# A hybrid decoder trunk: the position bias summed over its buckets on TensorE and brought back through memory

## The chip, the cores and the metric

The kernel runs on one NeuronCore of a Trainium2 chip. Its engines work side by side and meet at semaphores: TensorE (PE) multiplies matrices into PSUM, VectorE (DVE) and ScalarE (ACT) work elementwise, GpSimd (POOL) does a few small reductions here, and SyncE (SP) issues most DMAs; ACT can issue DMAs too, from its own queue. The metric is the device time of one execution in microseconds (us).

## The reference

Two layers over 256 tokens of width 1024. Each layer mixes tokens (differential attention and latent attention side by side) and then channels (a dense feed-forward in layer 0, eight experts of which each token takes two in layer 1). Every sub-layer is scaled and shifted by a vector that is computed from a condition `c`. The part that matters here is the bias of the differential attention: it depends on the distance of query and key, through 32 buckets, and is the same for both layers.

```
def rel_bucket(dist):
    n = jnp.maximum(dist, 0)
    nf = jnp.maximum(n, 1).astype(jnp.float32)
    large = MAX_EXACT + (jnp.log(nf / MAX_EXACT) / math.log(MAX_DISTANCE / MAX_EXACT)
                         * (N_BUCKETS - MAX_EXACT)).astype(jnp.int32)
    large = jnp.minimum(large, N_BUCKETS - 1)
    return jnp.where(n < MAX_EXACT, n, large)
...
for i in range(s // Q_BLOCK):
    q0, q1 = i * Q_BLOCK, (i + 1) * Q_BLOCK
    dist = positions[:, q0:q1, None] - positions[:, None, :q1]
    bias = jnp.transpose(rel_bias[rel_bucket(dist)], (0, 3, 1, 2)).astype(jnp.float32)
    logits = jnp.einsum('bqhmd,bkhmd->bhmqk', qb, kp).astype(jnp.float32) * scale + bias[:, :, None]
    logits = jnp.where(causal, logits, -jnp.inf)
...
mod = cond @ w_ada[l] + b_ada[l]
sh_a, sc_a, gt_a, sh_f, sc_f, gt_f = jnp.split(mod[:, None, :], ADA_CHUNKS, axis=-1)
h = rms_norm(x, g_attn[l]) * (1.0 + sc_a) + sh_a
x = x + (1.0 + gt_a) * token_mixer(h, ...)
```

## The kernel before

Every engine has a program written out by hand, one block of code per engine; the order of the statements in a block is the order of the engine's work, and semaphores carry the rest. All weights come as units of up to 128 x 2048 fp32 (1 MB) that SP loads into eleven slots (`raw`); the load of unit n waits until PE has finished unit n - 11. The order of units is `static_units`: eight "ada" units first (the condition's matrix for the first batch of shifts and scales), then ten units of the input projection, two for each of the groups `mq`, `mkv`, `dq`, `dk`, `dv`, then `uq` and `ukv`, then more ada units, which PE works off inside attention.

An ada unit is used as it lands (`ada_unit`: four matmuls of 32 columns by 512). Any other unit is split first: ACT rounds each half to fp32r (`act_hi`, into one of three `w_hi` slots), DVE takes the rest (`dve_lo`), and PE multiplies three products (`products`, L1271 to L1273). The activations are split in the same way: PE transposes them (`fill`), ACT evacuates with scale and shift (`evac_split`), DVE splits (`split_fill` into TH and TL).

The front of layer 0 runs so. SP loads `cols`, `consts`, the positions, `rb` (the bucket table, broadcast), `lam_rows` (the lambda vectors, broadcast) and `x`, then the units. ACT issues two gate rows, squares `x`; POOL makes the reciprocal root; DVE normalises `x` into `xn`. PE works the eight ada units off as they land, ACT copies their sum out (`ada_partials`), PE combines it (`ada_combine`), and DVE adds the offsets (`ada_take`, the `mod` of L903). Only then can ACT evacuate `h` and the projections begin.

The bias is a sum of steps: it begins with bucket 0, and for each of 31 thresholds DVE compares the distances with the threshold (`far`, L882) and adds the step of the table to the four heads, one update a head (L885). Every update passes over 384 keys (128 of the first query tile, 256 of the second). Buckets are spread over the front of DVE's program by `bias_more`: ten bucket steps of four heads ahead of `ada_take`, one behind each weight unit of the projections, the rest for heads 0 and 1 ahead of the rotation (`rope`), and the rest for heads 2 and 3 one in each step of attention. That gives 21 steps of four heads and 20 of two.

Attention has sixteen steps; in step s PE makes the scores of s (L1358), transposes the probabilities of s - 2 (L1371), multiplies the values of s - 3 (L1387) and works ada units off (two in steps 0 and 1, one in 2 to 5, none in 6 to 9, two in 10 and 11). In steps 7 to 9 it also combines an ada batch (L1297, L1301), whose `mod` and gates DVE takes (L903, L910) behind its bias step.

## Time and profile before

| what | value |
|---|---|
| median of three runs | 1493.85 us (1492.93 to 1494.84) |
| profiled execution, its own time | 1490.63 us |
| its span, first to last instruction | 1488.8 us |
| PE busy | 1363.4 us, 92% |
| DVE busy | 1121.9 us, 75% |
| ACT busy | 889.7 us, 60% |
| mean granted clock of PE | 0.947 |

The page shows that PE is busy nine tenths of the time or more from the dense stage on, and less in the first sixth of the span, which is layer 0's front and attention. Busy shares there say little by themselves: the chain of waits has to be followed by stretches, with the idle time in front of an instruction and what ended it. The profiled execution lies 3.2 us below the median of the runs.

### The profile page before, as it was taken

What the parts mean: (1) busy time and instruction counts of PE and PEld (TensorE: products, weight loads), DVE (VectorE), ACT (ScalarE), POOL (GpSimd) and SP (SyncE); (2) the same over time, 40 slices, a digit from 0 to 9 for tenths busy, and PEclk for the clock granted to TensorE, in tenths of its full rate; (3) what the DMA queues carried; (4) which work ended last, traced back from release to release, by engine and by line L of the source; (5) the groups of instructions that cost most, each with busy time, mean ns of one, the idle gap of its engine ahead of it and who ended that gap; (6) DMA issues with size and microseconds to landing.
All of it is one profiled execution on the core that took longest, in us unless ns stands there. A gap on an engine that the chain in (4) does not pass through costs nothing.

```text
span 1488.8 us, 20312 instructions
## 1 busy us (share of the span) xinstructions
PE 1363.4 (92%) x6604; PEld 1072.4 (72%) x6604; DVE 1121.9 (75%) x1560; ACT 889.7 (60%) x1355; POOL 18.7 (1%) x29
## 2 busy tenths in 40 slices
PE   3688987999997989859999999999999999999995
PEld 0666675777776767748878878788788787887883
DVE  6897764444445436578899899898998998998987
ACT  1544444333334546457777777777777777777774
POOL 0010000000000000000000000000000000000000
PEclk9898888999998987879999999999999999999997
DMA  9844543585852544209999899898998998998980
GB/s 361 309 170 169 232 193 127 198 319 211 332 173 97 213 157 174 85 31 347 335 359 343 338 347 355 336 341 337 357 343 339 343 355 339 337 364 328 348 307 28
DMA packets 57052, 401.14 MB, mean 269 GB/s; under 512 B 6448, under 2 KB 6832, under 8 KB 9776
## 3 DMA queue, kind: packets, MB, share of 16 engines
q1 hardware_dynamic: 56720, 399.52, 71.5%
q10 hardware_dynamic: 288, 1.05, 0.2%
q8 instruction: 26, 0.43, 0.1%
q14 instruction: 18, 0.15, 0.0%
HBM read 399.49 MB, written 1.05 MB: 269 GB/s over the span
## 4 chain that ended last, share of the span: by engine, by line
PE 74%; DVE 5%; issue 3%; ACT 2%; DVEq 0%; POOL 0%; ACTq 0%; POOLq 0%
PE bank L1271 22%; PE bank L1272 22%; PE bank L1273 21%; PE bank L1286 2%; PE bank L1483 2%; PE bank L1567 1%; DVE w_lo L450 1%; PE bank L1309 1%; PE bank L1358 1%; PE bank L1387 1%; ACT w_hi L444 1%; PE bank L1579 1%; PE bank L1580 1%; PE bank L1371 0%; ACT h L600 0%
## 5 line engine op out<-in xcount | busy, mean ns | idle before, releaser
L450 DVE TENSOR_TENSOR w_lo<-raw,w_hi 128x1024 fp32r<-128x1024 f32 (+2 forms) x666 | 769.2, 1207 | 115.5 <-ACT w_hi L444 115.3
L444 ACT ACTIVATE w_hi<-raw 128x1024 fp32r<-128x1024 f32 (+2 forms) x666 | 653.2, 1041 | 76.6 <-PE bank L1273 74.7
L1271 PE MATMUL bank<-w_hi,xg_hi 128*128 128x512 f32 x704 | 286.7, 407 | 4.1 <-DVE xg_lo L1212 4.1
L1272 PE MATMUL bank<-w_lo,xg_hi 128*128 128x512 f32 x704 | 279.6, 397 | 0.0
L1273 PE MATMUL bank<-w_hi,xg_lo 128*128 128x512 f32 x704 | 279.0, 396 | 0.0
L1271 PE MATMUL bank<-w_hi,TH 128*128 128x512 f32 (+2 forms) x440 | 171.5, 390 | 6.5 <-DVE w_lo L450 4.3
L1272 PE MATMUL bank<-w_lo,TH 128*128 128x512 f32 (+2 forms) x440 | 167.9, 382 | 0.0
L1273 PE MATMUL bank<-w_hi,TL 128*128 128x512 f32 (+2 forms) x440 | 167.7, 381 | 0.0
L1271 PEld LDWEIGHTS bank<-w_hi,xg_hi 128*128 128x128 f32 x704 | 132.9, 189 | 32.6 <-issue 4.3
L1273 PEld LDWEIGHTS bank<-w_hi,xg_lo 128*128 128x128 f32 x704 | 132.7, 189 | 31.8
L1272 PEld LDWEIGHTS bank<-w_lo,xg_hi 128*128 128x128 f32 x704 | 133.1, 189 | 28.0
L1271 PE MATMUL bank<-w_hi,expert_aT 128*128 128x512 f32 x352 | 140.3, 399 | 3.4 <-DVE expert_aT L1122 3.4
L1272 PE MATMUL bank<-w_lo,expert_aT 128*128 128x512 f32 x352 | 139.3, 396 | 0.0
L1273 PE MATMUL bank<-w_hi,expert_aT 128*128 128x512 f32 x352 | 139.1, 395 | 0.0
L728 ACT ACTIVATE expert_aT<-bank 128x256 fp32r<-128x256 f32 x88 | 33.9, 385 | 131.3 <-PE bank L1483 131.3
L1271 PEld LDWEIGHTS bank<-w_hi,TH 128*128 128x128 f32 x440 | 84.9, 193 | 30.8 <-issue 11.8
L722 ACT ACTIVATE silu<-bank 128x256 f32<-128x256 f32 x110 | 41.3, 386 | 93.9 <-PE bank L1273 93.9
L1273 PEld LDWEIGHTS bank<-w_hi,TL 128*128 128x128 f32 x440 | 84.5, 192 | 14.4
L1272 PEld LDWEIGHTS bank<-w_lo,TH 128*128 128x128 f32 x440 | 85.0, 193 | 13.1
L1271 PEld LDWEIGHTS bank<-w_hi,expert_aT 128*128 128x128 f32 x352 | 66.1, 188 | 22.4 <-issue 6.9
L1273 PEld LDWEIGHTS bank<-w_hi,expert_aT 128*128 128x128 f32 x352 | 66.1, 188 | 15.9
L1272 PEld LDWEIGHTS bank<-w_lo,expert_aT 128*128 128x128 f32 x352 | 66.1, 188 | 15.3
(232 smaller groups left out, 1283.3 us busy)
## 6 DMA issues: line engine op xcount, KB each, us to landing
raw<-in_w_moe SPq DMA_DIRECT2D x266, 1024.0 KB, 4.8
raw<-in_w_static SPq DMA_DIRECT2D x103, 1024.0 KB, 5.0
raw<-in_w_static SPq DMA_DIRECT2D x8, 576.0 KB, 4.5
raw<-in_w_static SPq DMA_DIRECT2D x4, 768.0 KB, 16.9
x<-in_x SPq DMA_DIRECT2D x1, 1024.0 KB, 8.8
out<-xn SPq DMA_DIRECT2D x2, 512.0 KB, 2.7
gate_a<-in_b_ada ACTq DMA_DIRECT2D x1, 512.0 KB, 8.6
gate_f<-in_b_ada ACTq DMA_DIRECT2D x1, 512.0 KB, 11.9
```

The source lines that it names most:

```text
L444: nc.scalar.activation(w_hi[:, u.hi_slot, hs], raw[:, u.slot, cs], ACT.Copy).then_inc(hi_ready, 1)
L450: nc.vector.tensor_tensor(w_lo[:, u.slot, cs], raw[:, u.slot, cs], w_hi[:, u.hi_slot, hs].bitcast(F32), ALU.subtract).then_inc(lo_ready, 1)
L722: nc.scalar.activation(silu[:, t, :], b[:, 0:FB], ACT.Silu).then_inc(silu_done, 1)
L728: nc.scalar.activation(aT[tiles][0][:, j % 2, 0:w], b[:, 0:w], ACT.Copy).then_inc(aT_hi_ready, 1)
L1271: nc.tensor.matmul(dst, hi, wh, start=first, stop=False)
L1272: nc.tensor.matmul(dst, hi, wl, start=False, stop=False)
L1273: return nc.tensor.matmul(dst, lo, wh, start=False, stop=last)
L1286: ins = nc.tensor.matmul(ADA[32 * g:32 * g + 32, :], cond_rep[:, k, :], raw[:, u.slot, g * NB:(g + 1) * NB], start=(k == 0), stop=(k == AD ...
L1309: ins = nc.tensor.transpose(bank[4 + f % 3][0:rows, i * P:(i + 1) * P], src, ident)
L1358: ins = nc.tensor.matmul(dst, q_[:, hh * SEQ + t * P:hh * SEQ + (t + 1) * P], k_[:, hh * SEQ:hh * SEQ + n], start=True, stop=True)
L1387: ins = nc.tensor.matmul(bank[5 + s % 2][:, hh * dvw:(hh + 1) * dvw], pT[s % 2][:, i * P:(i + 1) * P], v[:, k, h * dvw:(h + 1) * dvw], sta ...
L1483: ins = nc.tensor.transpose(b[:, i * P:(i + 1) * P], act_f[:, t, c * P:(c + 1) * P], ident)
```

## The change

The bias leaves DVE's hands as a sum. In a layout with (bucket, query mod 4) on the 128 partitions, DVE compares key positions with "query position minus threshold" (`reach`), 2048 numbers a round, six rounds (four for the second query tile, two for the first), into bf16 tiles `reached`. PE multiplies each with the bucket steps, cut into three bf16 parts (`step_w`), twelve matmuls of 32 columns by 512 a round, which sums over buckets; ACT copies each round from PSUM. The result has the wrong layout, so ACT writes it to memory with eight DMAs (`bias_scr`) and, behind `h`, reads it back with two into `bias`, where DVE adds the mask once, in the projections.

Other things move with it. SP's first loads lose `rb` and `lam_rows`; `lam_rows` now stands behind the eight ada units, and `consts` behind the positions. ACT's gate rows and the exponential of lambda move from the start to behind `h`. On PE a round stands behind each of the first six ada units, and three of the four `h` transposes behind unit 6. Weight units 0 and 1 are split ahead of and amid the splits of `h`, no longer after all of them. The two-head bias steps and `bias_more` are gone.

```diff
-BIAS_FRONT = 10
-BIAS_AT_UNIT = 1
-BIAS_IN_STEP = 1
-BIAS_SPLIT = 21
+BIAS_ROUNDS = [(1, i) for i in range(4)] + [(0, i) for i in range(2)]
...
+        bias_scr = [nc.dram_tensor(f"bias_scr{t}", (4, 8, 16, P * (t + 1)), F32).ap() for t in range(TILES)]
...
             sp.dma_start(cols[:], cols_in).then_inc(cols_loaded, 16)
-            sp.dma_start(consts[:], consts_in).then_inc(small_loaded, 16)
             sp.dma_start(pos_i[:], pos_cols).then_inc(small_loaded, 16)
             sp.dma_start(posk_i[:], pos_in.broadcast_to([P, SEQ])).then_inc(small_loaded, 16)
-            sp.dma_start(rb[:].rearrange("p b h -> p (b h)"),
-                         rel_bias.rearrange("(o b) h -> o (b h)", o=1).broadcast_to([P, BUCKETS * DIFF_HEADS])).then_inc(small_loaded, 16)
-            sp.dma_start(lam_rows[:].rearrange("p l a d -> p (l a d)"),
...
+            sp.dma_start(consts[:], consts_in).then_inc(small_loaded, 16)
             sp.dma_start(x[:], x_in.rearrange("o (t p) n -> p (o t) n", p=P)).then_inc(x_loaded, 16)
...
+                    for r, (t, i) in enumerate(BIAS_ROUNDS):
+                        act.wait_ge(bias_summed, r + 1)
+                        nc.scalar.activation(bias_e[:, r, :], bank[r % 4], ACT.Copy).then_inc(bias_evac, 1)
+                        if r in (3, 5):
+                            act.wait_ge(bias_evac, r + 1)
+                            rounds = bias_e[:, 0:4, :] if t == 1 else bias_e[:, 4:6, :]
+                            for c in range(4):
+                                act.dma_start(bias_scr[t][c].rearrange("i r k -> r i k"),
+                                              rounds[32 * c:32 * c + 16, :, :].rearrange("p i (a k) -> p (i a) k", k=P * (t + 1))).then_inc(bias_out, 16)
                     ada_partials(0, 0)
...
+                if l == 0:
+                    act_hi(act, split_unit(0))
                 evac_h("h", l)
                 if l == 0:
-                    for h in range(3):
-                        act_hi(act, split_unit(h))
+                    act.wait_ge(bias_out, 16 * 8)
+                    for t in range(TILES):
+                        act.dma_start(bias[:, :, P * t:P * (2 * t + 1)], bias_scr[t].rearrange("c i (q h) k -> (c i q) h k", h=DIFF_HEADS)).then_inc(bias_in, 16)
+                    act.dma_start(gate_a[:], b_ada[0:1, 2 * D:3 * D].broadcast_to([P, D])).then_inc(gate_a_row, 16)
+                    act.dma_start(gate_f[:], b_ada[0:1, 5 * D:6 * D].broadcast_to([P, D])).then_inc(gate_f_row, 16)
+                    act_hi(act, split_unit(2))
+                    act.wait_ge(lam_summed, 4)
+                    nc.scalar.activation(lam_exp[:], lam_sum[:], ACT.Exp).then_inc(lam_exped, 1)
...
+            def bias_round(r):
+
+                t, i = BIAS_ROUNDS[r]
+                n, k = 2 * (2 - t), P * (t + 1)
+                shape = [P, 4, n, k]
+                nc.vector.tensor_tensor(reached[r][:].rearrange("p c (a k) -> p c a k", k=k),
+                                        posk[:, 0:k].unsqueeze(1).unsqueeze(1).to_broadcast(shape),
+                                        reach[:, t, :, n * i:n * (i + 1)].unsqueeze(3).to_broadcast(shape), ALU.is_le).then_inc(bias_reached, 1)
...
                     for i in (3, 4):
                         dve_lo(dve, split_unit(h0 + 2 * gi + i))
-                        bias_more(BIAS_AT_UNIT)
+                    if (l, gi) == (0, 1):
+                        lambda_scales()
+                    if (l, gi) == (0, 3):
+                        dve.wait_ge(bias_in, 16 * TILES)
+                        link(nc.vector.tensor_tensor(bias[:], bias[:], const("mask").unsqueeze(1).to_broadcast([P, DIFF_HEADS, 384]), ALU.add))
...
+            def bias_sums(r):
+
+                pe.wait_ge(bias_reached, r + 1)
+                if r >= 4:
+                    pe.wait_ge(bias_evac, r - 3)
+                for part in range(3):
+                    for c in range(4):
+                        ins = nc.tensor.matmul(bank[r % 4][32 * c:32 * c + 32, :], step_w[:, part, :], reached[r][:, c, :],
+                                               start=(part == 0), stop=(part == 2), tile_position=(0, 32 * c))
+                ins.then_inc(bias_summed, 1)
...
             for k in range(ADA_UNITS):
                 ada_unit(0, 0, k)
+                if k < len(BIAS_ROUNDS):
+                    bias_sums(k)
+                if k == 6:
+                    pe.wait_ge(xn_ready, rms[("h", 0)] + 1)
+                    fill_tokens("h", 0, lambda t, c: xn[:, t, c * P:(c + 1) * P], range(6))
             ada_combine(0, 0, "cols")
```

On ACT, from the copy of the ada sum to the first evacuation of the projections, the kernel before has this (`ada_p` is the ada sum, `w_hi` 128x768 are units 0 and 1, 128x576 units 2 and 3, in halves):

```order
L592 ACTIVATE ada_p<-bank 128x512 [waits unit_done]
L600 ACTIVATE h_66<-bank,mod,mod_a 128x256 [waits filled,mod_ready]
...
L600 ACTIVATE h_66<-bank,mod,mod_a 128x256 [waits split_t,filled]
L600 ACTIVATE h_66<-bank,mod,mod_a 128x256
L444 ACTIVATE w_hi<-raw 128x768 [waits raw_loaded8]
...
L444 ACTIVATE w_hi<-raw 128x768 [waits raw_loaded9]
...
L444 ACTIVATE w_hi<-raw 128x576 [waits raw_loaded10]
```

The same stretch of ACT's program in the changed kernel:

```order
L673 DMA bias_scr<-bias_e 16x8x128 [waits bias_evac]
L673 DMA bias_scr<-bias_e 16x8x128 x3
L590 ACTIVATE ada_p<-bank 128x512 [waits unit_done]
L448 ACTIVATE w_hi<-raw 128x768 [waits raw_loaded8]
...
L598 ACTIVATE h_66<-bank,mod,mod_a 128x256 [waits filled,mod_ready]
...
L448 ACTIVATE w_hi<-raw 128x768 [waits raw_loaded9]
...
L685 DMA bias<-bias_scr 128x4x128 [waits bias_out]
L685 DMA bias<-bias_scr 128x4x256
L686 DMA gate_a<-in_b_ada 128x1024
L687 DMA gate_f<-in_b_ada 128x1024
L448 ACTIVATE w_hi<-raw 128x576 [waits raw_loaded10]
```

Units 0 and 1 moved up, ahead of and amid `h`; unit 2 now stands behind the wait for `bias_out` and four DMA issues, and four of the eight writes stand ahead of the ada sum's copy.

On DVE, from the normalisation of `x` to the first splits, the kernel before has (`far` and `bias` are one bucket step, `mod` is `ada_take`):

```order
L921 TENSOR_SCALAR xn<-x,rstd 128x1024
L882 TENSOR_SCALAR far_106<-dist 128x384 [waits bias_started]
L885 SCALAR_TENSOR_TENSOR bias<-far_106,rb_step,bias 128x384 [waits dve_step]
...
L903 TENSOR_TENSOR mod<-bank,cols 128x4x4 [waits ada_comb]
L915 SCALAR_TENSOR_TENSOR mod_a<-mod,cols 128x8 [waits ada_used]
L931 CAST TH<-h_66 128x512 [waits evacuated]
L933 TENSOR_TENSOR TL<-h_66,TH 128x512 [waits split_t]
```

In the changed kernel there stands:

```order
L928 TENSOR_SCALAR xn<-x,rstd 128x1024
L867 TENSOR_TENSOR reached_108<-posk,reach 128x2048
...
L867 TENSOR_TENSOR reached_112<-posk,reach 128x2048
L910 TENSOR_TENSOR mod<-bank,cols 128x4x4 [waits ada_comb]
L922 SCALAR_TENSOR_TENSOR mod_a<-mod,cols 128x8 [waits ada_used]
L454 TENSOR_TENSOR w_lo<-raw,w_hi 128x768 [waits hi_ready] x2
L938 CAST TH<-h_66 128x512 [waits evacuated]
L940 TENSOR_TENSOR TL<-h_66,TH 128x512 [waits split_t]
```

Ten bucket steps of five instructions each gave way to five rounds of one, and the low part of weight unit 0 moved ahead of the splits of `h`.

## Rows read from the trace of the kernel before

**Rows 1.** Busy time by stretch: us, PE, PEld, DVE, ACT, POOL, clock, DMA, GB/s

```profile
52.40:102.20 49.80, 49.78 (x242) 44.10 (x243) 44.41 (x72) 23.06 (x38) 4.78 (x3) 0.95 0.58 208
102.20:112.70 10.50, 3.73 (x27) 3.29 (x25) 7.92 (x15) 6.31 (x12) 0.00 (x0) 0.79 0.29 101
...
138.90:159.20 20.30, 20.30 (x150) 12.21 (x150) 18.87 (x50) 10.57 (x36) 0.00 (x0) 1.00 0.92 370
159.20:177.40 18.20, 15.30 (x58) 9.31 (x57) 10.86 (x29) 6.03 (x27) 0.00 (x0) 0.62 0.12 50
```

**Rows 2.** DVE groups by form, first 180 us: busy us, mean ns

```profile
L885 DVE SCALAR_TENSOR_TENSOR bias<-far,rb_step,bias 128x384 f32<-128x384 bf16 x124 | 69.3, 615 | 1.5
L450 DVE TENSOR_TENSOR w_lo<-raw,w_hi 128x1024 fp32r<-128x1024 f32 x14 | 16.5, 1222 | 4.5 <-ACT w_hi L444 4.5
```

**Rows 3.** Timeline of the front: start, us, instruction, [idle before it, releaser]

```profile
9.78 0.17 DVE L830 CAST posq<-pos_i 128x2 f32<-128x2 int32 x1 [6.50 <-DMA lam_rows<-in_diff_lambda]
...
16.23 0.18 DVE L862 TENSOR_SCALAR ang<-ang 128x32 f32<-128x32 f32 x1
...
20.07 1.42 DVE L921 TENSOR_SCALAR xn<-x,rstd 128x1024 f32<-128x1024 f32 x2 [2.62 <-POOL rstd L551]
...
32.29 1.50 PE L1286 MATMUL bank<-raw,cond_rep 128*32 128x512 f32 x8 [0.52 <-DMA raw<-in_w_static]
...
34.77 1.06 PE L1286 MATMUL bank<-raw,cond_rep 128*32 128x512 f32 x8 [0.98 <-DMA raw<-in_w_static]
...
36.55 1.06 PE L1297 MATMUL bank<-consts,ada_p 128*128 128x4 f32 x8 [0.72 <-ACT ada_p L592]
...
45.51 0.18 DVE L903 TENSOR_TENSOR mod<-bank,cols 128x16 f32<-128x16 f32 x1
...
52.42 0.69 PE L1271 MATMUL bank<-w_hi,TH 128*128 128x384 f32 x1 [4.31 <-DVE w_lo L450]
...
63.02 0.29 PE L1271 MATMUL bank<-w_hi,TH 128*128 128x288 f32 x1
```

**Rows 4.** DMA issues by line: count, KB each, median us from issue to landing

```profile
x<-in_x SPq DMA_DIRECT2D x1, 1024.0 KB, 8.8
gate_a<-in_b_ada ACTq DMA_DIRECT2D x1, 512.0 KB, 8.6
gate_f<-in_b_ada ACTq DMA_DIRECT2D x1, 512.0 KB, 11.9
...
posk_i<-in_positions SPq DMA_DIRECT2D x1, 128.0 KB, 3.4
```

**Rows 5.** Timeline of the DMA issues: start, us that the issue took

```profile
3.50 0.43 SPq L482 DMA_DIRECT2D x<-in_x  x1
...
9.78 0.39 ACTq L560 DMA_DIRECT2D gate_a<-in_b_ada  x1
...
10.22 8.33 SPq L494 DMA_DIRECT2D raw<-in_w_static  x1
```

**Rows 6.** Busy time by stretch where the first load ends, columns as above

```profile
54.00:56.00 2.00, 2.00 (x8) 2.00 (x7) 2.00 (x4) 0.39 (x1) 0.00 (x0) 0.50 0.75 307
56.00:58.00 2.00, 2.00 (x10) 2.00 (x10) 0.87 (x2) 0.69 (x1) 0.00 (x0) 0.72 0.12 51
```

**Rows 7.** Timeline of DVE ahead of the `mq` split

```profile
106.58 0.25 DVE L882 TENSOR_SCALAR far<-dist 128x384 bf16<-128x384 bf16 x1
...
108.99 0.42 DVE L931 CAST TH<-h 128x512 fp32r<-128x512 f32 x1
```

**Rows 8.** Timeline of ACT, DVE and PE around the rotation

```profile
125.85 1.08 ACT L625 ACTIVATE vm<-bank 128x512 f32<-128x512 f32 x2 [1.63 <-PE bank L1273]
...
128.97 0.49 DVE L1058 COPY kfull<-mkv 128x256 f32<-128x256 f32 x2
...
131.66 3.65 PE L1309 MATMUL bank<-consts,qfull 128*96 128x128 f32 x16 [5.85 <-DVE qfull L952]
```

**Rows 9.** Timeline of PE in attention, step 8

```profile
162.11 1.30 PE L1301 MATMUL bank<-ada_p,consts 32*128 32x512 f32 x2 [2.90 <-DVE mod L903]
```

More of the change, by code:

```diff
@@ L836, in _ @@
-            link(nc.vector.tensor_tensor(rb_step[:], rb[:, 1:BUCKETS, :], rb[:, 0:BUCKETS - 1, :], ALU.subtract))
-            for h in range(DIFF_HEADS):
-                ins = nc.vector.tensor_scalar(bias[:, h, :], const("mask"), rb[:, 0, h:h + 1], None, ALU.add)
-            ins.then_inc(bias_started, 1)
-            for l in range(DEPTH):
-                for i in range(2):
-                    nc.vector.tensor_tensor_reduce(out=rot[:, 2 * l + i, 0:QK], in0=lam_rows[:, l, 2 * i, :], in1=lam_rows[:, l, 2 * i + 1, :],
-                                                   scale=1.0, scalar=0.0, op0=ALU.mult, op1=ALU.add,
-                                                   accum_out=lam_sum[:, 2 * l + i:2 * l + i + 1]).then_inc(lam_summed, 1)
+            dve.wait_ge(small_loaded, 48)
@@ new lines, in _ @@
+            for i in range(3):
+                link(nc.vector.tensor_copy(step_part[:, i, :], step[:, i % 2, :]))
+                if i < 2:
+                    mark(nc.vector.tensor_tensor(step[:, (i + 1) % 2, :], step[:, i % 2, :], step_part[:, i, :], ALU.subtract))
+                link(nc.vector.tensor_tensor(step_w[:, i, 0:16].rearrange("p (q h) -> p q h", h=DIFF_HEADS),
+                                             col("delta").rearrange("p (q h) -> p q h", h=DIFF_HEADS),
+                                             step_part[:, i, :].unsqueeze(1).to_broadcast([P, 4, DIFF_HEADS]), ALU.mult))
@@ L891, in _, with lambda_sums @@
-            bias_work = bias_steps()
-            bias_count, in_attention = [0], [0]
-            def bias_more(n, until=2 * (BUCKETS - 1) - BIAS_SPLIT):
-                for _ in range(min(n, until - bias_count[0])):
-                    next(bias_work)
+            def lambda_sums():
+                dve.wait_ge(lam_loaded, 16)
+                for l in range(DEPTH):
+                    for i in range(2):
+                        nc.vector.tensor_tensor_reduce(out=lam_prod[:, 2 * l + i, :], in0=lam_rows[:, l, 2 * i, :], in1=lam_rows[:, l, 2 * i + 1, :],
+                                                       scale=1.0, scalar=0.0, op0=ALU.mult, op1=ALU.add,
+                                                       accum_out=lam_sum[:, 2 * l + i:2 * l + i + 1]).then_inc(lam_summed, 1)
@@ L1026, in layer_attention @@
                 if l == 0:
-                    bias_more(BIAS_FRONT)
+                    for r in range(1, 6):
+                        bias_round(r)
                     ada_take(0, 0, "cols")
+                    dve_lo(dve, split_unit(0))
                 for i in range(4):
                     split_fill(("h", l, i), 2 * i, 2)
+                    if l == 0 and i == 1:
+                        dve_lo(dve, split_unit(1))
                 if l == 0:
-                    for h in range(3):
-                        dve_lo(dve, split_unit(h))
+                    dve_lo(dve, split_unit(2))
+                    lambda_sums()
                 for gi in range(5):
@@ L1417, in layer_attention @@
                 pe.wait_ge(xn_ready, rms[("lat", l)] + 1)
[L1418 to L1419 removed]
+                fill_tokens("mq", l, lambda t, c: mq[:, t, c * P:(c + 1) * P], range(3))
+                fill_tokens("ckv", l, lambda t, c: mkv[:, t, c * P:(c + 1) * P], range(2))
                 pe.wait_ge(acc_act, acc_free[acc_of[("in", l, 4)]][1])
```

115 lines of the change are left out of this document (51 added, 64 removed).

## The prediction

> **What bounds the kernel now.** I read the stretches of the first 180 us first, since the change touches nothing behind layer 0's attention. TensorE (PE) is busy 49.78 of 49.8 us in the input projections and all 20.3 us in the first half of attention, so VectorE (DVE) work taken from those stretches buys nothing there. It is idle two thirds of the 10.5 us between the projections and the `uq` group, and 159.2 to 177.4 runs at a mean granted clock of 0.62 [rows 1]. Next, the DVE groups: the bias takes 124 updates of 615 ns [rows 2], and one bucket step of four heads holds DVE for 2.41 us, from 106.58 to the split at 108.99 [rows 7].
>
> Then the front in order of time. The stacked ada units arrive one per 2.48 us (32.29, 34.77); unit 7 starts at 34.77 and its combine is done at 37.6. But DVE takes the result only at 45.51, because ten bias steps stand ahead of `ada_take`: 7.9 us lost. The first projection matmul runs at 52.42, 6.9 us after that, because the four `h` fills are split before any weight unit is. The `mkv` group starts at 63.02, 10.6 us later [rows 3]. So three places can give time: the front, the waits ahead of `uq` and of the `qfull` transposes, and the stall in attention.
>
> **The DMA order.** `posk_i`, issued three issues of 0.47 ahead of `x`, at 2.08, landed at 5.5; `x`, with `rb` and `lam_rows` between them, landed only at 12.3 [rows 4, 5]. DVE's first real work waited to 9.78 for `lam_rows` [rows 3]. Without those two, `consts` (912 columns, 0.47 MB) and `x` (1.05 MB) follow at 2.48 us a MB: `x` at about 9.1, 3.2 earlier. The two gate rows (1 MB) also leave the front, another 2.5. So unit 7 lands near 29.
>
> **VectorE's new chain.** It starts at about 5.9 instead of 9.78. Its set-up is now 14 small operations (about 2.7), round 0, and the same angles. A 1024-wide fp32 tensor operation takes 1.22 us [rows 2], so a 2048-wide round costs 2.2 (pipelined) to 2.45; I take 2.25. Angles end near 13.5. From there to the end of the normalisation took 5.1 (16.4 to 21.5) [rows 3], so 18.6; five more rounds end at 29.9. That is 13.5 us where ten steps took 24.1.
>
> **TensorE and ScalarE (ACT) in the front.** The 72 bias matmuls stand between the units. No row shows a bf16 matmul of this shape; four 512-wide fp32 ones of a unit take 1.06 to 1.94 [rows 3], so twelve cost at most three such sets, 3.2 to 5.8, and at least about a quarter of that. I take 0.8, near the lower end, since the operands are half as wide; the upper end is weighed below. Then round 5 is summed at 30.7, unit 6 and three fills follow, unit 7 runs at 33.3 and its combine, 2.8 later, is done at 36.1. The reordering (unit 0 split on ACT ahead of `h`, on DVE ahead of its splits) leaves one `h` pair and one split before PE: about 3 instead of 6.9. PE would start the projections at 39.2 instead of 52.42: 13.2 us. At the upper price, five rounds of 3.2 and a unit each between them, the start slips to the mid-forties.
>
> **What takes most of that back.** After `h`, ACT now waits for `bias_out`, the landing of eight writes to memory. Behind that wait stand two bias reads, two gate rows, and `act_hi` of unit 2, without which `mkv` cannot start; DVE's `dve_lo` of unit 2 waits for it, and PE for that. The `mq` group covers the wait for 10.6 us only, to 49.8. From landing to PE takes four issues of 0.4 and two passes over 576 columns of 0.75 each, 3.3 in all. So the cover lasts if the writes land by 46.5.
>
> When do they land? The fourth round is out of PSUM near 27.7, the sixth near 31.4. The nearest rows are the only other DMAs on ACT's queue: gate_a landed 8.6 after its issue and gate_f 11.9, 3.7 us apart [rows 4, 5]. Half a MB is 1.2 us of data, so each DMA also waited 2.5, one weight unit of SP's queue. Per DMA, eight small writes need at least eight times 2.5 and up to eight times 3.7 from about 29.7: 50 to 59. Per byte (0.79 MB against 1.05) they need some 9 us: 38 to 41. I take the count, because the gap of 3.7 is a unit plus the DMA's own bytes. SP's backlog caps it: before, the DMA falls from 307 to 51 GB/s at 56 [rows 6]; less 5.7 for the earlier start, plus some 3 for `lam_rows` (moved behind the units) and the writes, it ends near 53.5. So the writes land about 54.
>
> The Trainium skill ("DMA: Bandwidth & Descriptors", Queues, rings and completion order) says that an engine goes round the queues that have work one packet at a time, and not byte by byte. The gap of 3.7 us between the two gate rows agrees, and by that rule too the writes would land near 54 and not near 40.
>
> `mkv` then starts at 57.3 against 63.02: 5.7. But PE has been idle since 49.8, so I let it restart at the lower of its two levels. The projections had such a start: 0.50 from 54 to 56 (1.2 of 2.4 GHz) [rows 6], and a mean of 0.95 over 49.8 us, which is 5 us at half speed, 2.5 lost [rows 1]. The front gives 5.7 - 2.5 = **3.2**. Once in the projections PE is saturated as before; the `bias_in` wait and the mask addition (1536 wide, some 1.7) replace two bias steps in DVE's queue and hide under it.
>
> **After the projections.** One step of 2.41 stands ahead of the `mq` split [rows 7], and the `ckv` evacuation, the `dk` transposes and `uq` hang on that split one behind the other: **2.4**. The rotation of q waits for the last of the ten two-head steps: `vm` is out at 126.93, the `kfull` copies start at 128.97, the transposes at 131.66 [rows 8]; without the steps the copies start at 126.95: **2.0**.
>
> **Attention.** To 159.2 PE is the bound: nothing. There it waits 2.90 for the `mod` that DVE, a step late under the bias, has not added [rows 9], and the rest runs slow. 15.3 us busy at 0.62 is 9.5 at full clock, in a stretch of 18.2 [rows 1]: at most 8.7. The steps after it hold no weight unit until step 10, so ACT or DVE may set them; I leave 1.2 for that: **7.5**, from 2.9 (the wait alone) to 8.7.
>
> The sum is 3.2 + 2.4 + 2.0 + 7.5 = 15.1. The profiled execution took 1490.63 (span 1488.8) and would take 1475.5; it lies 3.2 below the median of the runs, 1493.85, from which I get 1478.7. Layer 1, dense and MoE stages shift as a whole.
>
> **Rivals.**
> 1. The writes land by 46.5 (bytes count). The front gives the whole 13.2, 25.1 in all: 1468.8. For it: only 0.79 MB. Against it: the gap of 3.7. The skill's "DMA: Bandwidth & Descriptors" (Bandwidth, Measured) gives 0.95 us for a 64 KB load; by that figure eight writes are some 10 us, an estimate that leads to this rival; no row here shows a small transfer without a queue beside it.
> 2. Attention is bound elsewhere and only the wait is saved: 10.5 in all, 1483.4.
> 3. The writes come out only with the reads or after SP's backlog, at 62 (8.6 + 7 times 3.7 from 27.7): `mkv` at 65.3, the front -4.8, in all 7.1: 1486.8. With rival 2 as well: 2.5, 1491.4, no difference to be told.
> 4. Slower: ACT is held in its DMA issues. SP's unit 10 was held 8.33 us in its issue at 10.22, just when ACT issued its two, while ACT's took 0.39 [rows 5]. All eight write issues stand ahead of `ada_partials`. If each holds ACT for b, the combine moves to 28.9 + 8b + 1.7 instead of 36.1, and 25.1 is used up at b of about 4; at 5 the kernel is some 9 slower, 1503. Against it: SP has only 8 to 9 units outstanding at 28 us, since PE frees the slots later.
> That the bias work does not leave DVE is excluded by its order; that PE runs the rounds at its lower level (unit 7 near 40) would change little, since `mkv` waits to 57 anyhow.
>
> **Chances.** Forecast 0.50, rival 1 0.24, rival 2 0.08, rival 3 0.08, rivals 2 and 3 together 0.04, rival 4 0.06. A measurement of this kernel tells about 0.2% (3 us) from no change. Faster: 0.50 + 0.24 + 0.08 + 0.08 = 0.90; same 0.04; slower 0.06. The range runs from rival 1 with 2 to spare to rival 3: 1467 to 1487.
>
> **What would show it.** Right: DVE's `mod` near 36; PE's first projection matmul near 39; ACT idle after the last `h`, released by the writes near 54; `mkv` near 57 after an idle PE; `uq` 2.4 sooner after `dv`; no wait before the first gate combine, and clock 1.0 in attention to step 10. Wrong: no ACT idle there (rival 1), ACT's DMA issues of several us (rival 4), a clock that still falls in attention (rival 2).

## The result, and the profile after

The changed kernel takes 1459.55 us (median of four runs, 1458.04 to 1460.56) against 1493.39 us of the kernel before on the same chip: a ratio of 0.9775, 95% interval 0.9758 to 0.9792. That is 33.8 us less where 15.1 were forecast; 1478.7 was predicted, with a range from 1467 to 1487. The profiled execution took 1459.68 us with a span of 1457.8, so 31.0 us less than the profiled execution before, in the same measure.

Where the 31.0 us lie follows from a few instructions that both traces have, in the order of time (starts in us, TensorE's matmuls):

| | before | after | difference |
|---|---|---|---|
| first projection matmul | 52.42 | 40.73 | -11.7 |
| first `mkv` matmul | 63.02 | 60.00 | -3.0 |
| first `mq` transpose | 102.04 | 101.78 | -0.3 |
| `qfull` transposes | 131.66 | 127.64 | -4.0 |
| first `o` transpose behind attention | 202.7 | 188.5 | -14.2 |
| first matmul out of `dense_aT` | 267.1 | 253.9 | -13.2 |
| last one out of `dense_aT` | 456.1 | 441.3 | -14.8 |
| first matmul out of `xg` (MoE) | 663.1 | 648.2 | -14.9 |
| end of the span | 1488.8 | 1457.8 | -31.0 |

Up to the MoE loop the changed kernel is 14.9 us ahead, the forecast to within a microsecond, though 1.6 of it come in the dense stage, of which the forecast expected nothing. The other 16.1 us come in the MoE loop. In both no line of code differs.

**Layer 0.** The front's timeline (start, duration, instruction, [idle before it, releaser]; it answers to [rows 3] and, with the DMA issues marked ACTq, to [rows 5]):

```profile
7.94 0.17 DVE L847 CAST posq<-pos_i 128x2 f32<-128x2 int32 x1 [4.50 <-DMA consts<-in_consts]
...
18.76 1.42 DVE L928 TENSOR_SCALAR xn<-x,rstd 128x1024 f32<-128x1024 f32 x2 [3.65 <-POOL rstd L554]
...
29.88 2.77 ACTq L673 DMA_DIRECT2D bias_scr<-bias_e  x4
...
31.39 0.81 PE L1301 MATMUL bank<-reached,step_w 128*32 128x512 bf16 x12
...
33.81 1.80 ACTq L673 DMA_DIRECT2D bias_scr<-bias_e  x4
...
36.31 1.05 PE L1312 MATMUL bank<-consts,ada_p 128*128 128x4 f32 x8 [0.78 <-ACT ada_p L590]
...
37.40 0.18 DVE L910 TENSOR_TENSOR mod<-bank,cols 128x16 f32<-128x16 f32 x1 [6.22 <-PE bank L1312]
...
40.73 0.66 PE L1275 MATMUL bank<-w_hi,TH 128*128 128x384 f32 x1 [0.66 <-DVE TL L940]
...
54.26 1.29 ACTq L685 DMA_DIRECT2D bias<-bias_scr  x2
55.59 0.75 ACTq L686 DMA_DIRECT2D gate_a<-in_b_ada  x1
56.37 2.05 ACTq L687 DMA_DIRECT2D gate_f<-in_b_ada  x1
58.47 1.26 ACT L448 ACTIVATE w_hi<-raw 128x576 fp32r<-128x576 f32 x2 [15.44 <-issue]
...
60.00 0.61 PE L1275 MATMUL bank<-w_hi,TH 128*128 128x288 f32 x1 [8.54 <-DVE w_lo L454]
```

`mod` is taken 1.1 us behind the combine's start and no longer 9.0; the projections start at 40.73. Then ScalarE, whose last `h` ended at 43.0, waits for the eight writes until 54.26, spends 4.2 us in the issue of four loads, and makes unit 2 only at 58.47, so TensorE stands still for 8.54 us ahead of `mkv`. From issue to landing the writes took (DMA issues, median us last; [rows 4]):

```profile
bias_scr<-bias_e ACTq DMA_DIRECT2D x4, 128.0 KB, 9.5
...
bias_scr<-bias_e ACTq DMA_DIRECT2D x4, 64.0 KB, 16.4
```

And by stretches (columns as in [rows 1]; the last two answer to rows there):

```profile
52.00:56.00 4.00, 0.00 (x0) 0.00 (x0) 0.00 (x0) 0.00 (x0) 0.00 (x0) 0.96 1.03 422
56.00:60.00 4.00, 0.00 (x0) 0.00 (x0) 0.81 (x2) 1.51 (x3) 0.00 (x0) 0.50 1.04 377
60.00:64.00 4.00, 4.00 (x16) 4.00 (x17) 2.62 (x11) 3.80 (x7) 0.00 (x0) 0.50 0.76 288
```

```profile
138.90:159.20 20.30, 20.30 (x134) 13.36 (x135) 13.13 (x35) 10.46 (x36) 0.00 (x0) 1.00 0.91 379
159.20:177.40 18.20, 18.20 (x136) 11.13 (x136) 12.58 (x29) 14.45 (x42) 0.00 (x0) 1.00 0.75 300
```

From 52 to 56 no engine computes while the DMA engines move 422 GB/s, and TensorE comes back at the lower of its levels (0.50). The eight writes landed one behind the other, at 36.96, 38.70, 41.30, 44.10, 46.87, 49.50, 52.13 and 54.24: about 2.5 us apart, whether of 128 or of 64 KB, while the weight units of that time landed 2.6 apart (45.67, 48.29, 50.91, 53.54). In attention the stall is gone: 159.2 to 177.4 is busy throughout at clock 1.00, where it was 15.30 of 18.2 at 0.62.

**MoE.** The costliest groups of both pages (operation, count, busy us, mean ns): first the kernel before, then the changed one. Their count and their work are the same.

```profile
L1271 PE MATMUL bank<-w_hi,xg_hi 128*128 128x512 f32 x704 | 286.7, 407 | 4.1 <-DVE xg_lo L1212 4.1
L1272 PE MATMUL bank<-w_lo,xg_hi 128*128 128x512 f32 x704 | 279.6, 397 | 0.0
L1273 PE MATMUL bank<-w_hi,xg_lo 128*128 128x512 f32 x704 | 279.0, 396 | 0.0
...
L1271 PE MATMUL bank<-w_hi,expert_aT 128*128 128x512 f32 x352 | 140.3, 399 | 3.4 <-DVE expert_aT L1122 3.4
L1272 PE MATMUL bank<-w_lo,expert_aT 128*128 128x512 f32 x352 | 139.3, 396 | 0.0
L1273 PE MATMUL bank<-w_hi,expert_aT 128*128 128x512 f32 x352 | 139.1, 395 | 0.0
```

```profile
L1275 PE MATMUL bank<-w_hi,xg_hi 128*128 128x512 f32 x704 | 284.3, 404 | 4.2 <-DVE xg_lo L1216 4.2
L1277 PE MATMUL bank<-w_hi,xg_lo 128*128 128x512 f32 x704 | 276.3, 392 | 0.0
L1276 PE MATMUL bank<-w_lo,xg_hi 128*128 128x512 f32 x704 | 275.3, 391 | 0.0
...
L1275 PE MATMUL bank<-w_hi,expert_aT 128*128 128x512 f32 x352 | 138.6, 394 | 3.5 <-DVE expert_aT L1126 3.5
L1277 PE MATMUL bank<-w_hi,expert_aT 128*128 128x512 f32 x352 | 137.0, 389 | 0.0
L1276 PE MATMUL bank<-w_lo,expert_aT 128*128 128x512 f32 x352 | 137.0, 389 | 0.0
```

Summed, 1264.0 us became 1248.5: 15.5 us over 3168 matmuls, 5 ns each, and none of it is waiting. The same in a stretch of 100 us inside the loop, with equal clock; first before, then after:

```profile
900.00:1000.00 100.00, 99.57 (x476) 79.79 (x475) 90.09 (x98) 74.67 (x100) 0.00 (x0) 1.00 0.91 345
```

```profile
900.00:1000.00 100.00, 99.52 (x486) 81.53 (x485) 91.83 (x102) 76.26 (x102) 0.00 (x0) 1.00 0.92 353
```

TensorE gets through 486 matmuls instead of 476. One pass of the loop takes 98.4 us and no longer 100.5 (from the once-a-pass copy of `token_of`: 708.9 to 1412.5 in seven passes before, 693.2 to 1382.2 after). The distance from the start of one 512-wide matmul to the next (mean of all that follow within 300 ns) was 232 to 234 ns out of `xg` and `expert_aT` before, and is 227 to 229. Out of TH and TL, in the projections, it is 227 to 228 in both kernels.

### The profile page after: what moved, and what is told of

Read it like the earlier page. It is cut to its first block, busy times and chain, and to the rows that moved or that the text cites. A ratio compares the mean times of both kernels' runs of the same rounds, so it can differ in the third digit from the quotient of the medians.

```text
span 1457.8 us, 20277 instructions
## 1 busy us (share of the span) xinstructions
PE 1344.1 (92%) x6676; PEld 1072.9 (74%) x6676; DVE 1058.2 (73%) x1405; ACT 888.7 (61%) x1359; POOL 15.3 (1%) x29
## 4 chain that ended last, share of the span: by engine, by line
PE 75%; DVE 5%; issue 3%; ACT 2%; DVEq 0%; POOL 0%; ACTq 0%; POOLq 0%
PE bank L1275 22%; PE bank L1277 22%; PE bank L1276 22%; PE bank L1290 2%; PE bank L1500 2%; PE bank L1589 1%; DVE w_lo L454 1%; PE bank L1324 1%; ACT w_hi L448 1%; PE bank L1373 1%; PE bank L1402 1%; PE bank L1601 1%; PE bank L1602 1%; PE bank L1386 0%; ACT h L598 0%
## 5 line engine op out<-in xcount | busy, mean ns | idle before, releaser
L1276 PE MATMUL bank<-w_lo,xg_hi 128*128 128x512 f32 x704 | 275.3, 391 | 0.0
L1275 PE MATMUL bank<-w_hi,expert_aT 128*128 128x512 f32 x352 | 138.6, 394 | 3.5 <-DVE expert_aT L1126 3.5
L1277 PE MATMUL bank<-w_hi,expert_aT 128*128 128x512 f32 x352 | 137.0, 389 | 0.0
L1276 PEld LDWEIGHTS bank<-w_lo,TH 128*128 128x128 f32 x440 | 86.5, 197 | 13.2
L1276 PEld LDWEIGHTS bank<-w_lo,expert_aT 128*128 128x128 f32 x352 | 66.1, 188 | 13.2
## 6 DMA issues: line engine op xcount, KB each, us to landing
raw<-in_w_static SPq DMA_DIRECT2D x4, 768.0 KB, 16.4
```

Of the source, the lines that this page charges most:

```text
L1275: nc.tensor.matmul(dst, hi, wh, start=first, stop=False)
L1276: nc.tensor.matmul(dst, hi, wl, start=False, stop=False)
L1277: return nc.tensor.matmul(dst, lo, wh, start=False, stop=last)
```

## The experiments

What differs for an untouched loop is where its tiles lie. All tiles of a partition are laid out one behind the other by `sb`, and the change makes some of those ahead of the shared region larger and removes others (`cols` 96 bytes more, `pos_i` 256 more, `reach`, `step`, `step_part`, `step_w` new, `rb` and `rb_step` gone). The region of attention, dense and MoE tiles so starts at byte 172672, before at 172832: 160 bytes earlier. The buffers that TensorE streams as the moving operand (`raw`, `w_lo`, `w_hi`) and TH and TL stay where they were, at 128 over a multiple of 256. The stationary operand is the tile that the weight load (PEld in the views) takes in ahead of a matmul: `xg`, `expert_aT`, `dense_aT`, `token_of`, and TH and TL in the projections.

**First round: is it the place, and which tile's?**

The kernel before, region 32 bytes later:

```diff
+        top[0] += 32
         region = top[0]
```

> The kernel before with one edit: every tile of the shared region (attention, dense and MoE tiles) starts 32 bytes per partition later, so that the stationary tiles dense_aT, xg_hi, xg_lo, token_of and expert_aT start at a multiple of 64 bytes (before: 32 over one; in the changed kernel: a multiple of 128). Nothing else moves. Theory (the address of the stationary operand costs TensorE time at each load): the MoE pass goes from 100.5 to 98.4 us in 8 passes (-16.6), the dense stage loses 5 to 11 ns on each of its 192 matmuls out of dense_aT (-1.3), so 1493.4 - 17.9 = 1475.5 us, a ratio of 0.988; 512-wide matmuls follow one another after 227 ns in the MoE loop, not 233. Rival (code placement, DRAM placement, less traffic, or another change of the edit brought it): 1493.4 us, ratio 1.000, spacing 233 ns.

Measured: 1474.26 us, ratio 0.9896 (0.9866 to 0.9927). One added line of padding is worth nearly half of what the whole change brings. But a pass took 99.0 us and the spacing was 229, not 227: the theory is right in kind, and a multiple of 64 isn't the whole rule.

The changed kernel with the same line:

> The changed kernel with the same edit the other way: the region starts 32 bytes per partition later, so the stationary tiles stand 32 bytes over a multiple of 64, as they did in the kernel before. Theory (address): the dense and MoE stages give back their 17.9 us: 1459.6 + 17.9 = 1477.5 us, MoE pass 100.5 us; what is left of the gain against before (about 16 us, ratio 0.989) is the change proper. Rival (anything but the address): 1459.6 us, ratio 0.977.

Measured: 1473.35 us, ratio 0.9885 (0.9853 to 0.9917); pass 100.4 us, spacing 233. The gain in the MoE loop is gone, the one in layer 0 stays (first `o` transpose at 187.0).

Only `xg_hi` and `xg_lo` displaced:

```diff
+        top[0] += 32
         xg_hi = sb("xg_hi", [P, KC, SLOTS], F32R)
         xg_lo = sb("xg_lo", [P, KC, SLOTS], F32R)
+        top[0] += 32
```

> The changed kernel with only xg_hi and xg_lo moved to 32 bytes over a multiple of 64; every other tile of the region stays at a multiple of 64. Theory (each misplaced stationary tile pays for its own matmuls): the excess of the two traces over the matmuls out of xg is 9.6 us of 16.0 in the records, scaled to 16.6 about 10.0 us, so 1469.6 us, and spacing 227 ns for expert_aT, 231 to 237 for xg. Rival (the cost hangs on the whole region, or on the tiles that other engines write): 1459.6 us, or the whole 1477.5.

Measured: 1473.59 us, ratio 0.9885 (0.9853 to 0.9916), pass 100.4. `xg` paid (233 ns), and `dense_aT`, which had not moved, did not (227), as the theory has it. But `expert_aT`, 64 bytes later, paid as well (233), although it stood at a multiple of 64.

All but the stationary tiles displaced (paddings of 32 bytes ahead of and behind each of `xg`, `token_of`, `expert_aT`; `dense_aT` 32 bytes on):

> The changed kernel with everything in the region but dense_aT, xg_hi, xg_lo, token_of and expert_aT moved to 32 bytes over a multiple of 64: moe_out, xn_part, xg32, y_lo, silu, act_f and the attention tiles; the five stationary ones stand at a multiple of 64. Theory (stationary tiles alone): the MoE pass stays at 98.4 us and the whole at 1459.6 us, plus what the attention's stationary tiles may pay (under 1.5 us, since layer 1's attention took the same time in both kernels). Rival (what VectorE, ScalarE and the moving operand read and write at such addresses sets the pass): up to 1477.5 us.

Measured: 1470.11 us, ratio 0.9867 (0.9836 to 0.9899), pass 100.0: neither forecast. Here `expert_aT` stood at 64 over a multiple of 256 and took 227 to 231 ns by product, `xg` and `dense_aT` at 192 over one and took 233. So the rule by 64 bytes fell, and one by 256 bytes took its place: spacing by the stationary tile's remainder was some 227 at 128, 229 at 64, 233 at 32, 160 and 192.

**Second round: the remainder, or the distance to the moving operand?**

The kernel before, region 96 bytes later, so that its tiles stand at 128:

> The kernel before with the shared region 96 bytes later, so that its stationary tiles stand at 128 over a multiple of 256 bytes, the same remainder as the moving operand's buffers (raw, w_lo, w_hi) and TH, TL. What the earlier runs leave: spacing of 512-wide matmuls was 226.7 ns where both stand at 128, 229 with the stationary tile at 64, 233 at 32, 160 and 192. Theory (remainder by 256 decides): spacing 227, MoE pass 98.4 us, the whole about 17.9 us under the kernel before (ratio 0.988), which leaves some 15 us of the change's 33.8 to what the change does on purpose. Rival (64-byte alignment alone plus something of the changed program): spacing 229 and pass 99.0, as with the region 32 bytes later.

Measured: 1468.67 us, ratio 0.9854 (0.9815 to 0.9892), pass 98.4, spacing 227 everywhere.

The changed kernel with every tile 64 bytes later (`top` starts 64 higher):

> The changed kernel with every tile, the moving operand's buffers too, 64 bytes later: all stand at 192 over a multiple of 256, and their distance stays a multiple of 256. Theory A (the distance between stationary and moving operand by 256 decides): spacing 227, pass 98.4, 1459.6 us. Theory B (the stationary tile's own remainder decides; tiles at 192 took 233 ns): pass 100.4 and also the projections out of TH and TL, some 540 matmuls more that lose 6 ns each (3 us): about 1478 us.

Measured: 1456.76 us, ratio 0.9781 (0.9745 to 0.9818), pass 98.4, spacing 227. Tiles at 192 had cost 233 ns beside buffers at 128; beside buffers at 192 they cost nothing. It is the distance.

The changed kernel with the moving buffers alone 64 bytes later:

```diff
+        top[0] += 64
         raw_at = top[0]
...
         w_hi = sb("w_hi", [P, HIS, UNIT], F32R)
+        top[0] += 192
```

> The changed kernel with only the moving operand's buffers (raw, w_lo, w_hi) 64 bytes later; every stationary tile keeps its remainder of 128, TH and TL among them. Theory A (distance between stationary and moving operand): the distance is 192 everywhere, so spacing 229 everywhere, for the first time out of TH and TL too; MoE pass 99.0, 8 x 0.6 + some 1 us elsewhere: 1465 us. Theory B (each stationary tile's own remainder): 227 everywhere, 1459 us.

Measured: 1464.01 us, ratio 0.9827 (0.9811 to 0.9843), pass 99.03; means of 228 to 231 everywhere, out of TH and TL too, which no padding behind them had ever changed. Both numbers of theory A are met. Three more distances in one kernel:

> The changed kernel with its stationary tiles at three more distances from the moving operand's buffers, modulo 256 bytes: dense_aT 128, xg_hi and xg_lo 224, expert_aT 96 (so far: 0 gave 227 ns, 192 gave 229, 32, 64 and 160 gave 233). Theory (only where both fall on the same remainder, or 64 bytes under it, is the extra read hidden): all three above 227, most at 233; one look, and the time somewhere from 1465 to 1475 us. Rival (a rule by 128 bytes): dense_aT at 227.

Measured: 1474.31 us in a single execution, pass 100.5; 232 to 235 ns at all three distances. All results together, as mean spacing of 512-wide matmuls by the distance from the moving buffers to the stationary tile, modulo 256 bytes:

| distance | 0 | 32 | 64 | 96 | 128 | 160 | 192 | 224 |
|---|---|---|---|---|---|---|---|---|
| ns | 227 to 229 | 233 to 234 | 232 to 234 | 233 to 235 | 232 to 234 | 231 to 237 | 227 to 231 | 233 to 234 |

Each entry spans the means of the tiles and products at that distance. The changed kernel has 0, the kernel before had 160. The page's busy time of one product shows the order too (columns as in the groups above): the changed kernel with its region 32 bytes later (distance 32), then with every tile 64 later (0), then with the moving buffers alone 64 later (192).

```profile
L1278 PE MATMUL bank<-w_hi,xg_lo 128*128 128x512 f32 x704 | 279.3, 397 | 0.0
...
L1277 PE MATMUL bank<-w_hi,xg_lo 128*128 128x512 f32 x704 | 276.2, 392 | 0.0
...
L1279 PE MATMUL bank<-w_hi,xg_lo 128*128 128x512 f32 x704 | 277.6, 394 | 0.0
```

**Third round: the front.** ScalarE's wait moved behind `mkv`'s evacuation, the gate loads behind `dq`'s:

```diff
-                    act.wait_ge(bias_out, 16 * 8)
-                    for t in range(TILES):
-                        act.dma_start(bias[...], bias_scr[t]...).then_inc(bias_in, 16)
-                    act.dma_start(gate_a[:], ...)
-                    act.dma_start(gate_f[:], ...)
...
+                    if l == 0 and name == "mkv":
+                        act.wait_ge(bias_out, 16 * 8)
+                        for t in range(TILES):
+                            act.dma_start(bias[...], bias_scr[t]...).then_inc(bias_in, 16)
+                    if l == 0 and name == "dq":
+                        act.dma_start(gate_a[:], ...)
+                        act.dma_start(gate_f[:], ...)
```

> The changed kernel with ScalarE's wait for the eight bias writes and the two bias reads moved behind mkv's evacuation, and the two gate loads behind dq's. The unit-2 weights are then made at 43.0 us instead of 58.5, TensorE goes on from mq to mkv at 51.3 without its 8.5 us of idleness, and the projections after it run at the higher clock (mkv's first matmuls took 0.45 us, at the higher clock 0.24 to 0.33): 8.7 + about 3 = 11 to 12 us less, 1448 us. Rival (another wait ends just behind it: the weights' landing, VectorE's w_lo, or the bias mask): under 5 us less, above 1455 us.

Measured: 1450.14 us, ratio 0.9734 (0.9693 to 0.9775), faster than both kernels. The `mq` transposes come at 90.0 instead of 101.8, 11.8 us sooner, and the span is 11.0 shorter than the changed kernel's. Its timeline (columns as above):

```profile
42.98 1.29 ACT L448 ACTIVATE w_hi<-raw 128x576 fp32r<-128x576 f32 x2
...
51.01 0.29 PE L1277 MATMUL bank<-w_hi,TH 128*128 128x288 f32 x1
...
57.70 0.62 ACTq L694 DMA_DIRECT2D bias<-bias_scr  x1
58.17 1.06 ACT L448 ACTIVATE w_hi<-raw 128x1024 fp32r<-128x1024 f32 x1
58.34 0.64 ACTq L694 DMA_DIRECT2D bias<-bias_scr  x1
```

Unit 2 is made at 42.98, and `mkv` starts at 51.01 straight behind `mq`, at 0.29 us a matmul, not 0.45. The bias reads go out between weight units, and nobody waits for them.

The weight queue held instead, until the bias writes have landed:

```diff
+                if n == 12:
+                    sp.wait_ge(bias_out, 16 * 8)
                 if n >= RAW:
                     sp.wait_ge(unit_done, done_of[n - RAW])
```

> The changed kernel with the weight queue held at unit 12 until the eight bias writes have landed; ScalarE's wait stays where it is. Theory (the writes landed at 54 because they shared the DMA engines with prefetched weights at 422 GB/s): the writes issued from 29.9 to 35.6 us land within about 5 us of the last, near 40, ScalarE meets no wait at 43.0, its four loads are issued by 47.1, the unit-2 weights stand at 48.4, and mkv follows mq at 51.3: 1448 us. Rival (the writes' own cost, eight of them with rows of 512 B and 1 KB: 16.4 us after issue whatever else moves): landing stays near 51 to 54, 1458 to 1462 us, and the held weights come later.

Measured: 1448.79 us, ratio 0.9722 (0.9683 to 0.976). The writes' landing and the stretch in which the queue was held:

```profile
bias_scr<-bias_e ACTq DMA_DIRECT2D x4, 128.0 KB, 6.8
...
bias_scr<-bias_e ACTq DMA_DIRECT2D x4, 64.0 KB, 4.5
```

```profile
36.00:40.00 4.00, 1.66 (x8) 1.57 (x8) 0.47 (x3) 2.14 (x4) 0.00 (x0) 0.76 0.66 213
40.00:44.00 4.00, 2.26 (x8) 1.92 (x9) 3.93 (x7) 4.00 (x8) 0.00 (x0) 0.50 0.49 145
```

With 213 and then 145 GB/s on the DMA engines instead of some 420, the last four writes take 4.5 us, not 16.4, and all eight have landed by 40.98: it was the weights beside them. Whether these held the writes up in the DMA engines or in the memory, the run does not separate. ScalarE meets no wait behind `h`. The issues themselves got longer (3.60 us for four, 1.80 in the changed kernel), and the projections began 2 us later for it.

**Fourth round: what VectorE's bias steps cost.** From the kernel before with the region 96 bytes later, the bias steps behind the front taken out:

> The kernel before with the region 96 bytes later (the run that stood at 1468.7 us) and without those bias steps on VectorE that come after the first ten; so part of the bias of layer 0 is left out, and nothing takes its place. The front is the kernel before's. What the steps cost behind the front is then seen alone. By the prediction's terms: 2.4 (uq, ckv) + 2.0 (rotation) + 7.5 (attention) = 11.9, so 1456.8 us; by the two traces, mq's transposes to the o transposes took 100.7 us before and 86.7 in the changed kernel: 14.0, so 1454.7 us. Rival (those stages are bound elsewhere, and the changed kernel is faster there for its earlier front or its tiles' addresses): under 5 us, above 1463 us.

> As the run with the front steps alone, and the ten steps in the front left out too: no bucket steps at all, nothing in their place. It is the bound for any way of making this bias. Theory (the round trip through memory costs the changed kernel ScalarE's wait, some 11 us, and next to nothing else): first projection near 41 us, mkv straight behind mq, the o transposes near 177 us as in the changed kernel with its wait moved, 1468.7 - 26 = 1443 us. Rival (the reordered front itself, with lambda and gates out of the way, brings much of the gain): first projection near 52 us as in the kernel before, 1454 us.

Measured: 1484.44 us, ratio 0.9965 (0.9952 to 0.9978), and 1502.56 us, ratio 1.0088 (1.0071 to 1.0105): both far above what was expected. The edits took out the calls at the weight units and in attention, but a third call ahead of the rotation was still there, and made up for all that had been skipped for heads 0 and 1: 64 steps of [rows 2] in one piece in the first kernel, all 104 in the second. TensorE's wait there in the second kernel (columns: who waited, for what, us in total, times, longest); in the first it was 29.2 us:

```profile
PE bank L1307 <- DVE qfull L953: 54.5, 1, 54.5
```

So they don't say what they were meant to. They do show that the kernel before had its steps well hidden: 104 of its 124 in one place keep TensorE waiting for 54.5 us. With that call taken out too:

```diff
-                            bias_more(BUCKETS)
...
-                        bias_more(BIAS_IN_STEP)
...
-                        bias_more(BIAS_AT_UNIT)
...
-                bias_more(BUCKETS, BUCKETS - 1)
```

> The kernel before with the region 96 bytes later, and of its 124 bias steps on VectorE only those of the first ten buckets (40 steps, in the front); the rest is left out, also the 64 that the two earlier runs of this kind still made ahead of the rotation. The front stays the kernel before's. By the prediction's terms: 2.4 (uq, ckv) + 2.0 (rotation) + 7.5 (attention) = 11.9, 1468.7 - 11.9 = 1456.8 us; by the two traces, 14.0 from mq's transposes to the o transposes, 1454.7 us. From the first score to the o transposes 44.7 us, as in the changed kernel and in the run whose attention held no bias step, against 55.4 with them. Rival (those stages are bound elsewhere): above 1463 us.

Measured: 1458.63 us, ratio 0.98 (0.9781 to 0.982). The steps behind the front are worth 10.0 us by the medians and 13.6 by the two spans (1467.7 and 1454.1); from `mq`'s to the `o` transposes it takes 87.1 us, not 101.4: 14.3, where 11.9 (the prediction's terms) and 14.0 (the traces) stood to choose. The `qfull` to the `o` transposes alone take 62.4 us, not 71.8. From the first score to the `o` transposes it is 55.3; the changed kernel has 54.7 and the padded kernel before 65.7, so both figures for this stretch in the expectation were some 10 us too small. Attention holds 1.00 from 133 to 173 us; two of its stretches:

```profile
153.00:163.00 10.00, 10.00 (x67) 6.29 (x66) 6.07 (x18) 6.50 (x28) 0.00 (x0) 1.00 0.33 136
163.00:173.00 10.00, 10.00 (x73) 5.73 (x73) 6.74 (x15) 7.21 (x16) 0.00 (x0) 1.00 1.00 397
```

The ten buckets of the front left out as well:

> The same with the forty front steps left out too: no bucket step at all, nothing in their place; the bound for any way of making this bias in this schedule. Theory (what the changed kernel's front still lacks is ScalarE's wait for the bias writes): the front gains what the earlier run of this kind showed (first projection 46 us, not 52; mq's transposes 95.8, not 101.8), and the rest as in the run with the front steps: 1454.7 - 6 = 1449 us, a few us under the changed kernel and beside the changed kernel with its wait moved (1450). Rival (the round trip costs the changed kernel more than that one wait): under 1443 us.

Measured: 1453.64 us, ratio 0.9765 (0.9741 to 0.9789); in the span 6.6 us less than with them, all of it in the front (first projection matmul at 44.97, `mq`'s transposes at 94.4). The executions of these two kernels scatter by several us, so the stretches of the two traces are compared and not the medians (5.0 apart). The changed kernel reaches the `mq` transposes at 101.8, as late as the kernel before, for its wait; with the wait moved, at 90.0, earlier than a kernel that makes no bias steps at all, because units 0 and 1 are split ahead of and amid the `h` splits: both have `mod` at nearly the same time (37.92 without bias steps, 37.48 with the wait moved), but the first projection matmul follows 7.1 us behind it in the one and 3.3 in the other.

## Why the prediction was wrong, point by point

**The step that failed** is the last sentence of the sum, "Layer 1, dense and MoE stages shift as a whole". They don't: the change moved their tiles by 160 bytes, that took the distance between moving and stationary operand from 160 to 0 modulo 256, and each of the loop's 3168 matmuls came about 5 ns sooner behind the one before it, 16.1 us in the MoE loop and about 1.6 in the dense stage. The part-by-part list of the change has semaphores, DMAs and instructions, and not one word on the new sizes of `cols` and `pos_i`, on the new tiles ahead of the region and on the two that went. The rivals all stood in layer 0. The trace of before could have asked the question: its matmuls out of `xg` and `expert_aT` followed one another after 233 ns, those of the same width out of TH after 227, at the same clock, with TensorE never idle.

The Trainium skill ("SBUF — State Buffer", Who interferes with whom) has two read ports for TensorE, one for the moving operand and one for LDWEIGHTS, which it calls independent, and one shared port pair elsewhere as the only place of contention. These runs differ: with both operands' contents, order and engines unchanged, 64 bytes between them take the mean spacing from some 227 ns to some 229 (distance 192) or 233 (distance 64). The measurement decides; what in the memory or the array makes it so, no run here shows.

**The front, 3.2.** Measured 0.3. Confirmed: `mod` (37.40, "near 36"), the start of the projections (40.73, 39.2), a round of twelve bias matmuls (0.81 at the higher level, 1.47 to 1.53 at the lower; 0.8), the wait and its end (54.26, 54). The count of the writes was the right measure, at about 2.5 us a write; but the 54 was taken from SP's backlog, which was to end near 53.5, and that was wrong: the DMA engines still moved 377 GB/s from 56 to 60. So the hit on 54 is in part luck. The term that was too small is from landing to TensorE, "four issues of 0.4 and two passes", 3.3: the issues took 4.2 together and the whole 5.7, so `mkv` came at 60.00 and not at 57.3. The loss for restarting at the lower level was 2.8 (3.0 ahead at `mkv`, 0.3 at the `mq` transposes), 2.5 forecast; at clock 1.00, in the run with the wait moved, the same stretch takes 39.02 us and not 41.78. The run with the queue held shows what the count rested on, namely competition: without the weights the last four writes land in 4.5 us. The Trainium skill ("DMA: Bandwidth & Descriptors", Queues, rings and completion order) has the engines go round the queues by packets; 16.4 against 4.5 us is what sharing with another queue would give, but that turns by packets set the 2.5 us a write, no run here shows. Rival 4 was real in a small way: eight write issues took 4.6 us (2.77 and 1.80), 0.57 each, far from the 4 each that would have decided.

**`uq`/`ckv`, 2.4, and the rotation, 2.0.** The `dk` transposes came 2.7 sooner (108.45 against 111.12), 2.4 behind what the front gave: as forecast. The `qfull` transposes came 4.0 sooner, so the rotation gave 1.3; TensorE now waits 3.91 us there, [rows 8] had 5.85.

**Attention, 7.5 (2.9 to 8.7).** From the `qfull` to the `o` transposes 10.1 us, above the bound: the 1.2 that I kept back for ScalarE and VectorE was not needed, the clock held at 1.00 to 177.4 us, and 0.4 came ahead of the first score (the `o` transposes at 188.5 and the `qfull` ones at 127.64, against 202.7 and 131.66). The remaining 1.0 is not accounted for. That VectorE's steps made the difference is shown: without them, and with nothing else changed, the stretch from `mq` to `o` shrank by 14.3. That the wait of 2.90 is what brought the clock down in attention is not shown; the last section has a run that speaks against it as the only cause.

**The sum.** 14.2 at the `o` transposes, 13.2 at the first dense matmul, 14.9 at the MoE loop, for 15.1. That it came so close is in part luck: the front gave 2.9 less than forecast and the rotation 0.7, attention 2.6 more, and 1.6 of the 14.9 belong to the distance. Up to the `o` transposes what was argued gave 14.2; some 18 us of another kind (16.1 and 1.6) were not seen.

With equal effect of the distance on both sides the change itself is worth 11.9 us by medians (1468.67 to 1456.76, distance 0 in both) or 16.7 (1490.01 to 1473.35, distances 160 and 32, both at 233 ns). By the spans of the same four kernels it is 13.6 or 16.2, and 2.2 us of that difference lie in one stretch, from the `o` transposes to the dense stage. There the granted clock was 0.92 in the kernel before with padding of 32 or 96 bytes (62.4 us) and 0.84 to 0.86 in every other kernel here (64.1 to 66.7 us). First the kernel before with 96 bytes, then the changed one (columns as in [rows 1]):

```profile
203.23:265.61 62.38, 52.73 (x230) 43.10 (x231) 33.38 (x44) 26.73 (x42) 2.12 (x3) 0.92 0.38 127
```

```profile
188.53:253.94 65.41, 55.77 (x231) 45.45 (x232) 33.38 (x44) 26.70 (x42) 2.12 (x3) 0.84 0.35 121
```

The last 12 us of the dense stage differ in the same way: the clock was 0.86 in the kernel before and in the changed kernel, and 1.00 in the two kernels of the 11.9. The dense stage took 187.4 us in the changed kernel and 185.8 in those two, all three at distance 0. What sets the clock in these two places stays open.

## What to carry to other kernels

A tile whose size changes moves every tile that is laid out behind it; list these moves with the other parts of a change, and compare the spacing of like matmuls between stages before calling any stage bound. In a loop bound by fp32r matmuls like this one, try stationary and moving operands at the same remainder by 256 bytes: one line of padding was worth 21 us of the span here, more than the rewrite of the bias (some 18 of them by spacing, the rest by the clock in the two places named above). And a wait for a DMA on a busy engine belongs behind the work that others need from that engine: moved so, it gave another 7 to 9 us (1450.14 against 1456.76 and 1459.55 with the wait in its place).

## What was not expected of the hardware

The spacing of fp32r matmuls of 512 columns depends on the distance of their two operands' addresses modulo 256 bytes: 227 to 229 ns at 0, 227 to 231 at 192, mostly 232 to 235 at the other six multiples of 32. And the granted clock can fall without the stall that the prediction blamed: in the run with 64 bias steps ahead of the rotation, attention holds no bias step and TensorE was busy, yet from 180 to 190 us it was granted 0.53 (columns as in [rows 1]):

```profile
170.00:180.00 10.00, 10.00 (x75) 7.44 (x74) 6.86 (x21) 6.05 (x20) 0.00 (x0) 1.00 1.01 426
180.00:190.00 10.00, 10.00 (x33) 6.83 (x32) 4.32 (x10) 3.74 (x19) 0.00 (x0) 0.53 0.15 63
```

Two other runs without bias steps in attention held 1.00 over it, one without such a stop ahead of it and one with a longer one. What brought the clock down was not tried.
